# Mixture: the order of a unit's twelve products, and the place of the wait for the low piece

**Trace summary.** One profiled execution on the slowest core, in us unless ns is written; L12 is line 12 of the kernel. 1 busy time (PEld: TensorE's weight loads), 2 busy tenths in 40 slices (PEclk: granted clock), 3 DMA queues, 4 the chain that ended last, 5 costly groups with the idle time before them and its releaser, 6 DMA issues.

```text
span 2211.5 us, 26568 instructions
## 1 busy us (share of the span) xinstructions
PE 2147.6 (97%) x9788; PEld 1486.3 (67%) x9788; DVE 1660.4 (75%) x1849; ACT 1231.3 (56%) x1302; POOL 203.3 (9%) x242
## 2 busy tenths in 40 slices
PE   8999999999998999999999999999999999999996
PEld 5868768768764666666666656778756666666664
DVE  6775765766767888889889764555488988888887
ACT  5212213113215788787887644445457778787874
POOL 0000000000021111110001020000121001110011
PEclk9999999999999999999999999999999999999998
DMA  8544434435425999999999910001179999999995
GB/s 292 171 134 134 147 101 153 157 110 161 154 68 228 343 399 405 394 383 391 388 373 389 365 56 23 22 17 40 61 271 357 405 400 388 393 380 387 382 379 201
DMA packets 181838, 552.94 MB, mean 250 GB/s; under 512 B 14406, under 2 KB 35515, under 8 KB 181243
## 3 DMA queue, kind: packets, MB, share of 16 engines
q1 hardware_dynamic: 174192, 529.97, 64.0%
q0 software_dynamic: 4992, 17.57, 3.1%
q10 hardware_dynamic: 2570, 4.29, 0.5%
HBM read 526.15 MB, written 25.62 MB: 250 GB/s over the span
## 4 chain that ended last, share of the span: by engine, by line
PE 92%; DVE 3%; ACT 2%; issue 1%; POOL 1%; DMA 0%; ACTq 0%; POOLq 0%; DVEq 0%
PE ps L1955 87%; PE ps L1958 5%; ACT W_HI L350 0%; DVE B L1446 0%; POOL SMALL L668 0%; DVE X L1447 0%; POOL SMALL L667 0%; ACT QN_HI L350 0%; ACT B L821 0%; DVE B L1732 0%; DVE W_LO L1687 0%; DVE B L1326 0%; DMA B<-xn_rows,ROWI 0%; ACT W L350 0%; DVE IDX L1647 0%
## 5 line engine op out<-in xcount | busy, mean ns | idle before, releaser
L1687 DVE TENSOR_TENSOR W_LO<-RAW_W,W_HI 128x2048 fp32r<-128x2048 f32 x384 | 873.1, 2295 | 136.4 <-ACT W_HI L350 132.2
L350 ACT ACTIVATE W_HI<-RAW_W 128x2048 fp32r<-128x2048 f32 x384 | 731.4, 1918 | 179.2 <-PE ps L1955 151.4
L1955 PE MATMUL ps<-W_HI,XET_HI 128*80 128x512 f32 x1056 | 334.9, 396 | 6.6 <-DVE B L1728 5.8
L1955 PE MATMUL ps<-W_LO,XET_HI 128*80 128x512 f32 x1056 | 332.1, 393 | 0.0
L1955 PE MATMUL ps<-W_HI,XET_LO 128*80 128x512 f32 x1056 | 331.6, 393 | 0.0
L1955 PEld LDWEIGHTS ps<-W_HI,XET_HI 128*80 128x80 f32 x1056 | 155.6, 148 | 93.0 <-DVE B L1728 6.7
L1955 PEld LDWEIGHTS ps<-W_LO,XET_HI 128*80 128x80 f32 x1056 | 156.7, 148 | 88.2 <-issue 0.7
L1955 PEld LDWEIGHTS ps<-W_HI,XET_LO 128*80 128x80 f32 x1056 | 156.6, 148 | 87.2 <-issue 0.9
L1413 DVE SCALAR_TENSOR_TENSOR ADA_SUM<-ADA_RAW,NCOL,ADA_SUM 128x512 f32<-128x512 f32 x280 | 191.2, 746 | 0.0
L1955 PE MATMUL ps<-W_HI,HTE_HI 128*80 128x512 f32 x480 | 150.1, 394 | 0.0
L1955 PE MATMUL ps<-W_LO,HTE_HI 128*80 128x512 f32 x480 | 149.4, 392 | 0.0
(11 more groups left out here) (283 smaller groups left out, 3218.7 us busy)
## 6 DMA issues: line engine op xcount, KB each, us to landing
RAW_W<-in_moe_w_gate_dram SPq DMA_DIRECT2D x128, 1024.0 KB, 6.3
RAW_W<-in_moe_w_up_dram SPq DMA_DIRECT2D x128, 1024.0 KB, 6.4
RAW_W<-in_moe_w_down_dram SPq DMA_DIRECT2D x128, 1024.0 KB, 7.1
ADA_RAW<-in_ada_w_dram SPq DMA_DIRECT2D x80, 512.0 KB, 3.6
RING_RAW<-in_ret_w_in_dram SPq DMA_DIRECT2D x48, 512.0 KB, 4.6
RING_RAW<-in_ret_w_out_dram SPq DMA_DIRECT2D x16, 512.0 KB, 4.5
W<-in_ada_w_dram SPq DMA_DIRECT2D x6, 1024.0 KB, 11.8
mix_rows<-B SPq DMA_DIRECT2D x10, 512.0 KB, 8.7
```

Of the source, the lines that this page charges most:

```text
L350: return nc.scalar.activation(out, in_, ACT.Copy, scale=scale)
L1687: V_.tensor_tensor(W_LO[:, slot], RAW_W[:, slot], W_HI[:, (place + i) % HSLOTS].bitcast(F32), ALU.subtract).then_inc(MS_["lo"], 1)
L1955: return T.matmul(out, lhsT, rhs, start=first, stop=last)
```

**Starting point.**

| | before |
|---|---|
| median of 3 runs | 2215.67 us (2212.07 to 2215.81) |
| the profiled execution: its time, its span | 2213.3 us, 2211.5 us |
| PE busy | 2147.6 us (97%) |
| PE weight loads busy | 1486.3 us (67%) |
| VectorE busy | 1660.4 us (75%) |
| ScalarE busy | 1231.3 us (56%) |
| split into low pieces, L1687 | 384 instructions, 873.1 us, mean 2295 ns |
| rounding to high pieces, L350 | 384 instructions, 731.4 us, mean 1918 ns |
| chain that ended last | PE 92%, of it L1955 87% |
| mean granted TensorE clock | 0.987 |

**Task.**

```python
def expert_choice_ffn(h, w_router, w_gate, w_up, w_down):
    ...
    xe = jax.vmap(lambda hb, ib: hb[ib])(h, idx)
    a = jnp.einsum('becd,edf->becf', xe, w_gate)
    u = jnp.einsum('becd,edf->becf', xe, w_up)
    ye = jnp.einsum('becf,efd->becd', jax.nn.silu(a) * u, w_down) * gate[..., None].astype(h.dtype)
    ...
```

**Patch.** The function for one block (part) becomes a function for one unit (unit_products). It waits for the high piece, makes the eight products that read W_HI for both blocks, then waits for the low piece and makes the four that read W_LO. The counter "used" goes up after the tenth and the twelfth product instead of the sixth and the twelfth. down_half is as before.

```diff
--- before.py
+++ after.py
@@ -2319,28 +2319,34 @@
                         last = tr(ps[:, 6 + k // 4, k % 4 * P:(k % 4 + 1) * P], XG[:, k * P:(k + 1) * P])
                     last.then_inc(MS_["xg_tr"], 1)
 
-                def part(base, place, n, out, tokens, k):
-
-
-                    unit, at = n // 2, n % 2 * PART
-                    if n % 2 == 0:
-                        pe.wait_ge(MS_["lo"], b["lo"] + base + unit + 1)
-                    halves = W_HI[:, (place + unit) % HSLOTS, at:at + PART], W_LO[:, (place + unit) % WSLOTS, at:at + PART]
-                    for i, (x, w) in enumerate(((0, 0), (0, 1), (1, 0))):
+                def unit_products(base, place, n, out, tokens, k):
+
+                    unit = n // 2
+                    hi, lo = W_HI[:, (place + unit) % HSLOTS], W_LO[:, (place + unit) % WSLOTS]
+
+                    def rows_by(weights, x, j, first, final):
                         for half in range(2):
-                            last = mm(ps[0:ROWS, out + half, :], tokens[x][:, k, :], halves[w][:, half * HALF:(half + 1) * HALF],
-                                      k == 0 and i == 0, k == KD - 1 and i == 2)
-                    last.then_inc(MS_["used"], 1)
+                            last = mm(ps[0:ROWS, out + half, :], tokens[x][:, k + j, :], weights[:, j * PART + half * HALF:j * PART + (half + 1) * HALF],
+                                      first and k + j == 0, final and k + j == KD - 1)
+                        return last
+
+                    pe.wait_ge(MS_["hi"], b["hi"] + base + unit + 1)
+                    for j in range(2):
+                        rows_by(hi, 0, j, True, False)
+                        rows_by(hi, 1, j, False, False)
+                    pe.wait_ge(MS_["lo"], b["lo"] + base + unit + 1)
+                    for j in range(2):
+                        rows_by(lo, 0, j, False, True).then_inc(MS_["used"], 1)
 
                 def up(base, place, n, par, lo, hi):
 
                     tokens = (XET_HI[:, par], XET_LO[:, par])
-                    for i in range(lo, hi):
-                        part(base, place, n + i, 2 * (i // 2 % 2), tokens, i // 4 * 2 + i % 2)
+                    for i in range(lo, hi, 2):
+                        unit_products(base, place, n + i, 2 * (i // 2 % 2), tokens, i // 4 * 2)
 
                 def down(base, place, n, lo, hi):
-                    for i in range(lo, hi):
-                        part(base, place, n + i, 4, (HTE_HI[:], HTE_LO[:]), i)
+                    for i in range(lo, hi, 2):
+                        unit_products(base, place, n + i, 4, (HTE_HI[:], HTE_LO[:]), i)
 
                 def down_half(base, place, half, i):
 
```

**Outcome.** Run time stayed within half a per cent, up by 0.17%.

| | before | after |
|---|---|---|
| median of 19 runs each | 2213.5 us (2209.67 to 2216.34) | 2216.79 us (2214.15 to 2220.72) |
| ratio, 95% interval | | 1.0017 [1.0011, 1.0024] |
| profiled execution: time, span | 2213.3 us, 2211.5 us | 2216.1 us, 2214.3 us |
| granted clock | 0.987 | 0.988 |

The kernel became slower by about 3.3 us. The difference is small, but it lies clear of zero.

The account below looks back on a forecast made before the run. The prediction took TensorE to set the pace, busy all of 100 us in the first mixture. From 2215.7 us it took about 1 for late low pieces and added 0 for the wait: 2214.5 us, 2210 to 2219 in 8 cases of 10.

Parts of the forecast that it names:

- the change removes nothing that TensorE executes: In every unit: twelve products in both kernels, same banks, each with its own weight load, so no time change there.
- The price of the added wait: One satisfied wait of TensorE in the middle of each of 376 units, priced at zero.
- the seam between up- and down-products: Such waits already stand there before the change; starts lie 0.45 us apart for two products, against 0.46 inside a unit.
- The strongest way to slower: Middle wait stops loading weights ahead, exposing 0.15 us in each of 376 units: 56 us, 2272 us; slower by over 0.2%: 0.07.
- The possible gain: Waits for a late low piece, once at the start of each mixture: at most about 1 to 2 us come back.
- The signal for the first half of a unit: "used" rises after the tenth product instead of the sixth; nobody waits for it in the stretches read.

**Why the prediction was wrong.**

**What happened.** The change made the kernel slower by 0.17% (2213.5 to 2216.79 us, ratio 1.0017 [1.0011, 1.0024]). The forecast was 2214.5 us in a range of 2210 to 2219 us, with 87% for a difference within 0.2%. The time came into the range, but the small movement went the other way than the 1 us that I forecast as gain. That the time came as near as 2.3 us is partly luck: the sum started from 2215.67 us, the median of three runs, and the median of 19 is 2213.5. Against that start the miss is 4.3 us, a gain of 1 forecast and a loss of 3.3 measured.

**The main cause.** The new order of the products changes the sequence in which a unit's twelve products take the two blocks of contraction rows, and TensorE starts its products a little further apart in that sequence: 2776.4 ns a unit instead of 2766.7, 376 times, 3.7 us. With the blocks of the last four products exchanged and all else left as changed, the unit took 2764.3 ns and the kernel 2212.48 us, a ratio of 1.0000 [0.9991, 1.0009] to the kernel before. With the new order alone, behind the old single wait, the whole loss stayed (2216.61 us, 2776.5 ns). With the sequence of blocks of the kernel before and the high and low pieces exchanged inside it, the unit stayed at 2766.7 ns, so the pieces are not what counts. Why TensorE's starts depend on the sequence is open: a block fixes both the tokens that are loaded as weights and the columns that stream from the weight slot, and no run separated the two. The sequence is not all of it either: the same new order made some units 12 ns shorter and others up to 48 ns longer.

**The step that failed: "the change removes nothing that TensorE executes", so twelve products a unit are priced alike in any order.** The count was right and so was the weight load under each product. The missing term of the sum was the distance between starts. I read it as 0.46 us for a pair, to two digits after the point; a difference of 10 ns in 2767 is under 1 ns a product and cannot be seen so, yet it comes 376 times. Nothing in the rows that I had read of the kernel before prices an order that had not run; my fault is that I put the order at nothing without a reason. Afterwards the change shows as 461 products in 100 us before and 460 after.

**The price of the added wait: right.** The forecast put a satisfied wait in the middle of the unit at zero, from the seam between up- and down-products. With the wait added to the old order the kernel took 2213.5 us and a unit 2766.8 ns; with six waits a unit, 2213.48 us and 2766.9 ns. The strongest way to slower that I named, a weight load laid bare at each such wait, 56 us, did not occur.

**The possible gain: wrong in place.** I expected 1 to 2 us from two late low pieces and put them at the start of each mixture. The trace after has the same two waits, 0.5 us of products and 1.4 us of weight loads. These are two views of one stop each: at each of the two late pieces a weight load waited 0.7 us, which left the products idle for only 0.24 us. By window, both kernels have one in each mixture's last stretch, none before. This is the last expert's down product, a function that the change leaves alone. In the kernel before the timeline reads there:

```profile
1257.53 0.39 PE L1955 MATMUL ps<-W_HI,XET_LO 128*80 128x512 f32 x1
1258.16 0.46 PE L1955 MATMUL ps<-W_HI,XET_HI 128*80 128x512 f32 x1 [0.24 <-DVE W_LO L1687]
```

and in the kernel after:

```profile
1259.74 0.39 PE L1955 MATMUL ps<-W_HI,XET_LO 128*80 128x512 f32 x1
1260.37 0.46 PE L1955 MATMUL ps<-W_HI,XET_HI 128*80 128x512 f32 x1 [0.24 <-DVE W_LO L1687]
```

Single products of one half at a time, not pairs, mark that function. In the 376 units that were changed, no low piece was ever late, so there was nothing to gain.

**The signal for the first half of a unit: right.** I expected nobody to wait for it. Moved in the changed kernel from the tenth product to the fourth, it left the time at 2217.24 us and the unit at 2776.3 ns.

**The other engines: no part.** In two kernels that leave out most of the other engines' work (loads, roundings and subtractions of 64 of 2048 columns, so their outputs are not the reference's), VectorE was busy 16 us in 100 instead of 87 and the memory moved 32 GB/s instead of 389, and the two orders still lay apart by 9.7 ns a unit (2766.9 and 2776.6) and 3.8 us in the medians (2211.63 and 2215.41). The Trainium skill says in "SBUF — State Buffer", section "SBUF: two separate sides", that DMA and the engines reach SBUF (the memory on the chip that holds the tiles) by separate ports and that TensorE never waits there for anyone. The trace agrees: the means by place in the unit are equal to 0.1 ns with and without the others' traffic.

**What to carry to other kernels.**

Before a wait is moved, look in which window, and in which function, it was really late: two late pieces in the untouched last expert promised a gain that the changed code could not have. Where TensorE is busy without a gap, reordering its products is itself a change of cost, here between 2764 and 2776 ns for the same twelve products; measure it over hundreds of repetitions, by the first and last start of an instruction that runs once per round, and not by two digits of one timeline. A satisfied wait carried by a weight load was free here, and five more of them in each unit were free too, so in a stream like this such waits can stand where correctness wants them.

**What the runs showed of the hardware.**

- The distance between starts of these products (128 rows, 80 columns of weights, 512 streamed columns, weights loaded anew for each, full granted clock 1.00) is not a constant. Those up to 262 ns nearly all lie between 224 and 238 ns in the first mixture of the kernel before, and the pattern repeats: in the loop, most units of the same place in the turn differ by no more than 1 ns from turn to turn. Averaged over the loop's units in the first, second, third and fourth slot of W_HI, the twelve distances (again without those above 262 ns) sum to 2777, 2768, 2743 and 2750 ns. The four sums are the same within 1 ns in the kernel with the silent engines and in the one with pieces exchanged inside blocks. In the changed kernel they are 2785, 2781, 2758 and 2753. Single neighbours of the same work differ more: in the kernel before a unit of 2784 ns stands in front of one of 2733 ns, 51 ns apart, five times what the change moved in the mean.
- The Trainium skill gives in "TensorE: Matmul & The Clock Gate", section "Back-to-back issue gap", 2.5 ns above the streamed columns at 2.4 GHz for an isolated product, about 216 ns at 512 columns, and about 131 ns for a stream of pairs of weight load and product. Here the mean is 230 ns (2760.1 / 12) at a granted clock of 1.00, 14 ns above the first and 99 ns above the second figure; the measurement decides, for this type and this stream.
- Which of the two pieces a product streams, and which of the two token pieces is loaded as its weights, did not move the mean distance at any place of the unit by more than 0.1 ns, in the sequence of blocks of the kernel before. Kernels that multiplied mostly old weights kept the pace too.
- Not tried: other distances in memory between the token tiles of neighbouring blocks, or between the blocks in a weight slot, which would separate the two things that a block fixes.
